# The first three FFN chunks of a decoder layer in another order

### What does this kernel compute?

```python
D_MODEL, BATCH, SEQ, FFN_HIDDEN = 1024, 8, 2048, 2816
...
merged = gate_a * (y_a @ w_a_out) + gate_b * (y_b @ w_b_out)
x = x + merged @ w_o
h2 = rms_norm(x, g_ffn)
x = x + (silu(h2 @ w_ffn_gate) * (h2 @ w_ffn_up)) @ w_ffn_down
gate_p = sigmoid(rms_norm(x, g_ple_gate) @ w_ple_gate + b_ple_gate)
x = x + gate_p * rms_norm(p @ w_ple, g_ple)
return rms_norm(x, g_final)
```

### What does the change do?

The list of the chunks per half step is another. Before, each token half is computed for chunks 1 and 2, then for chunk 0. After, it is computed for chunks 0 and 1, then for chunk 2. The transposes of the third and fourth token tile stay between the two steps of the first half. The order of the weight tiles in their nine slots follows the list. The evictions keep the order 0, 1, 2.

```diff
-HALF_COLS = ((1, 2), (0,))
+HALF_COLS = ((0, 1), (2,))
```

### What does the profiler show before the change?

How to read it: one execution, slowest core, us unless ns; L and a number is a source line. 1 busy time by engine, 2 the same in 40 slices (tenths; PEclk the granted TensorE clock), 3 DMA queues, 4 the chain that set the end, 5 groups by cost and what they waited for, 6 DMA issues and landing times.

```text
span 1194.0 us, 18317 instructions; the slowest of 8 cores (1179.8 to 1194.0 us)
## 1 busy us (share of the span) xinstructions
PE 1011.6 (85%) x5824; PEld 480.0 (40%) x5824; DVE 656.4 (55%) x983; ACT 521.3 (44%) x744; POOL 149.0 (12%) x277
## 2 busy tenths in 40 slices
PE   1627759997858988999989999999999999899994
PEld 1214324543323433445434444464434444544441
DVE  6599647345746453666854545838653463322234
ACT  3646453357543362235674443248652342221133
POOL 7111212110110120010001210000000110000011
PEclk9957879998978998999999999999989999999997
DMA  9996999999986846939875648645434656354321
GB/s 201 199 188 120 136 151 233 240 197 192 185 119 165 234 150 181 277 89 231 206 199 151 212 118 241 229 154 160 140 79 112 196 204 213 126 192 142 105 98 71
DMA packets 85422, 204.08 MB, mean 171 GB/s; under 512 B 33168, under 2 KB 36304, under 8 KB 85328
## 3 DMA queue, kind: packets, MB, share of 16 engines
q1 hardware_dynamic: 73008, 161.57, 43.3%
q0 software_dynamic: 11888, 40.74, 23.9%
q10 hardware_dynamic: 432, 0.59, 0.2%
HBM read 204.54 MB, written 44.83 MB: 209 GB/s over the span
## 4 chain that ended last, share of the span: by engine, by line
PE 56%; DVE 13%; issue 12%; ACT 8%; DMA 7%; SPq 2%; POOL 2%; DVEq 0%; ACTq 0%; POOLq 0%
PE ps L802 30%; PE ps L977 6%; PE ps L950 5%; PE ps L1007 4%; PE ps L987 3%; DVE lcx L1353 2%; PE ps L962 2%; SPq L667 2%; DMA slot<-w_bf 2%; DMA slot<-wall 2%; PE ps L809 2%; DMA u_rows<-w 1%; PE ps L997 1%; DMA x_res<-x 1%; ACT hm L1018 1%
## 5 line engine op out<-in xcount | busy, mean ns | idle before, releaser
L802 PE MATMUL ps<-h,slot 128*128 128x512 bf16 x1216 | 280.4, 390 | 11.9 <-ACT ftmp L1018 8.2
L802 PE MATMUL ps<-hm,slot 128*128 128x512 bf16 x896 | 217.6, 393 | 19.3 <-ACT hm L1018 7.4
L802 PEld LDWEIGHTS ps<-h,slot 128*128 128x128 bf16 x1216 | 120.1, 100 | 164.9 <-issue 32.9
L1489 DVE TENSOR_TENSOR hid<-ftmp,ps 128x512 bf16<-128x512 f32 x88 | 59.3, 683 | 165.9 <-ACT ftmp L1018 113.9
L802 PEld LDWEIGHTS ps<-hm,slot 128*128 128x128 bf16 x896 | 87.8, 100 | 133.5 <-issue 41.2
L977 PE MATMUL ps<-slot,hid 128*128 128x512 bf16 x384 | 87.4, 384 | 3.8 <-DVE hid L1489 3.8
L1018 ACT ACTIVATE hid<-ps,hcol 128x512 f32<-128x512 f32 x58 | 39.4, 685 | 108.5 <-PE ps L802 108.5
L1018 ACT ACTIVATE ftmp<-ps 128x512 f32<-128x512 f32 x88 | 51.2, 597 | 73.9 <-PE ps L802 58.9
L1353 DVE SCALAR_TENSOR_TENSOR lcx<-a2r,colp_sb,lcx 128x512 f32<-128x512 bf16 (+1 forms) x96 | 74.2, 772 | 10.3
L987 PE MATMUL ps<-slot,hid 128*128 128x512 bf16 x320 | 73.7, 384 | 0.0
L720 POOL TENSOR_SCALAR rcol<-stat 128x1 f32<-128x1 f32 x80 | 21.8, 272 | 407.5 <-ACT hid L1144 144.1
(11 more groups left out here) (196 smaller groups left out, 1342.6 us busy)
## 6 DMA issues: line engine op xcount, KB each, us to landing
slot<-w_bf SPq DMA_DIRECT2D x185, 512.0 KB, 5.4
slot<-wall POOLq DMA_DIRECT2D x63, 512.0 KB, 14.3
w_bf<-slot SPq DMA_DIRECT2D x52, 512.0 KB, 9.9
x_res<-x SPq DMA_DIRECT2D x16, 512.0 KB, 10.2
out<-x_res SPq DMA_DIRECT2D x16, 512.0 KB, 3.7
w_bf<-wall POOLq DMA_DIRECT2D x11, 512.0 KB, 21.0
stmp<-x SPq DMA_DIRECT2D x10, 512.0 KB, 7.4
gB<-gains SPq DMA_DIRECT2D x8, 512.0 KB, 6.0
```

Source lines behind the costliest of these rows:

```text
L802: mm = e.matmul(bank, lhsT=w[:, c0 + k * step:c0 + k * step + 128], rhs=rhs(k), start=(k == 0), stop=(k == kt - 1))
L1489: e.tensor_tensor(out=blk(hid, i), in0=F(i % 2), in1=bank_of(("fu", b, i)), op=ALU.mult).then_inc(drained_by(("fu", b, i)), 1)
```

### What were the times without the change?

| | |
|---|---|
| time, median of 3 runs (lowest to highest) | 1199.26 us (1193.31 to 1257.38) |
| span of the profiled execution, slowest core | 1194.0 us |
| spans of the other cores | from 1179.8 us |
| TensorE matmuls busy | 1011.6 us, 85% |
| VectorE busy | 656.4 us, 55% |
| ScalarE busy | 521.3 us, 44% |
| half-token chunk matmuls (L962), duration of one | 0.273 us, 384 of them |
| waits of TensorE just before L962 | 3.2 us (issue) and 1.5 us (ScalarE, transposed tokens) |

### Did it help?

The edit saved 0.54% of the run time.

| | before | after |
|---|---|---|
| time, median of 17 runs each | 1198.98 us | 1193.58 us |
| lowest | 1192.53 us | 1186.92 us |
| ratio after to before | | 0.9946, 95% interval 0.9922 to 0.9971 |
| TensorE, VectorE, ScalarE busy | 1011.6, 656.4, 521.3 us | 999.6, 656.4, 522.1 us |

The kernel became faster by 0.54%, which is 6.5 us of 1199; the interval reaches from 3.5 to 9.4 us. The ratio and its interval leave out the slow executions, in which the cores of one die ran at a lower granted clock, so the ratio is not the quotient of the two medians (0.9955). The lower sum of busy TensorE time is no saving: 5731 matmul records stand in the trace after and 5824 in the one before, so 93 are missing there.

The account below looks back on a forecast made before the run. TensorE was taken as nearly gapless, held by short waits for PSUM banks ScalarE and VectorE had not emptied. Gains of 2.3, 2.3, 0.24 and near nothing made about 5 us of 1199, giving 1194 us, range 1187 to 1202 us.

Parts of the forecast that it names:

- The main cause: First three chunks: evictions of chunks 0 and 1 and the table load fall under chunk 2's matmuls, leaving only chunk 2.
- VectorE's third product: Second block: begins near 550.0 instead of 551.89, when chunk 2's up half is full; convolution and S5 rotation start 1.9 us earlier.
- 2.3 us for the second block: Second block: gain from shorter TensorE waits, 0.62 + 1.18 + 0.5 = 2.3 us.
- 2.3 for the third: Third block: planned like the second, so the same gain of 2.3 us.
- 0.24 for the fourth: Fourth block: TensorE's wait for chunk 0's banks, which chunk 3 uses, goes away, 0.24 us.
- nothing for the first: First block: gain near nothing, because other matmuls stand ahead of chunk 3.
- 0.62 us for the bank of chunk 3: Second block: chunk 3 uses chunk 0's banks and makes TensorE wait 0.62 us, which is to go.
- 1.18 us for the rotation products of the scan: Second block: TensorE's 1.18 us wait for convolution and S5 rotation, covered by their starting 1.9 us earlier.
- 0.52 us for the gates: Second block: most of the 0.52 us wait for the r and i gates is covered, counted as 0.5 us.
- the wait at bank 3: Chunk 0's up half: half pass begins 537.34, reaches it 1.75 us later; bank freed at 538.51, so it should just pass.
- which chunks are full early: Half-token matmuls: chunks 0 and 1 full 3.5 us before chunk 2, half the last two steps' 7.30 us.
- the weights: Only in the bad case: late weights besides a gate-half wait, three blocks losing 1.2 us or more each, about 1204 us.

### Why was the prediction right, and which of its steps were not?

**The main cause.** The gain came from the evictions. The first three FFN chunks are always evicted in the order 0, 1, 2; before, chunk 0 was finished last, so ScalarE idled 4.75 us, loaded its table and then evicted three chunks in a burst while TensorE waited. With the change chunk 0 is finished first, ScalarE idles 1.26 us, and two of the three evictions run under chunk 2's matmuls. VectorE's third product then begins 2.3 us earlier, counted from the first half-token matmul, and the convolution and rotation of the scan behind it move with it. From the first half-token matmul to chunk 7, the second block fell from 31.8 to 29.5 us and the third from 31.6 to 29.2 us. Two experiments show that in these stretches the order of the evictions relative to the matmuls does it. With matmuls and weights as before and only the evictions put in the order of finishing (1, 2, 0), the stretches were 29.0 and 28.7 us. With the change kept and the evictions put in the order 2, 0, 1, they were 32.2 and 32.0 us, and the kernel took 1.0038 of the time before (0.9986 to 1.0091), which shuts out the 0.9946 of the change. In the whole time the first of the two gained nothing that stands clear of the noise: 0.9987 (0.9942 to 1.0033).

**The size.** About 5 us, or 0.4%, was forecast and 1194 us; measured were 1193.58 us and a ratio of 0.9946, and 0.9944 (0.9922 to 0.9967) in a second comparison. The terms were 2.3 us for the second block (measured 2.3), 2.3 for the third (2.4), 0.24 for the fourth (0.4), and nothing for the first (a loss of 0.4). The sum of the four blocks, 4.6 us, lies below the middle of the measured gain of 6.5 us and within its interval of 3.5 to 9.4 us.

In the second block each of the waits that were to vanish did: 0.62 us for the bank of chunk 3, 1.18 us for the rotation products of the scan, and 0.52 us for the gates; so did a fourth of 0.20 us at the gates, which had no term. The match of 2.3 with 2.3 is partly luck. It is a net figure: with only the evictions reordered, where no new wait arises, the same stretch fell by 2.8 us. So the gain was put too low by about 0.4 us, and the wait at bank 3, put at nothing, took about as much back. In the same way VectorE's third product was to begin 1.9 us earlier, at 550.0, when chunk 2 is full. But the half-token matmuls of the kernel before end at 549.02, and the product came 2.3 us earlier, and 2.8 us with only the evictions reordered.

**What failed: the wait at bank 3.** It was said that the half pass, the half-token matmuls of the first three chunks, reaches the up half of chunk 0 1.75 us after its start, so that bank 3 "should just pass". Bank 3 holds the up product of chunk 0, and ScalarE has to empty it of the last scan projection first, which it did 1.17 us after the start of the pass in the kernel before. Eight half-token matmuls stand ahead of the up half, not sixteen, and they take about 0.87 us, half of the 1.75 us of sixteen. TensorE does wait there in the first three blocks. The profile shows 0.28 us of idle time, but the whole half pass grew from 11.7 to 12.1 us, so the cost is 0.4 us in each, some 1.3 us in all. With chunk 1 computed ahead of chunk 0 it went back to 11.7 us.

**What failed: which chunks are full early.** It was said that chunks 0 and 1 are full 3.5 us before chunk 2, half of the 7.30 us that the last half-token matmuls take. Those are 64 matmuls, which are three half steps: chunk 2 first half, chunks 0 and 1 second half, chunk 2 second half. So chunk 0 is full 3.5 us and chunk 1 1.75 us before the end. The result didn't suffer, because the table load and the first eviction fill the time until chunk 1 is full. But it does matter which chunk comes first: with the matmul order 1, 0, 2 the first chunk to be evicted is the second to be finished, ScalarE idles 3.01 us, and the stretch is 30.1 us.

**What the sum left out: the weights.** The change moves the weight tiles along with the matmuls, and I gave this no term. Moving the two apart costs about as much as the change gains, some 5 us. With the new matmul order and the old weight order the kernel took 0.9994 (0.9971 to 1.0017) of the time before, although the second and third block kept their 29.4 and 29.2 us; beside it the change itself took 0.9944. With the new weight order and the old matmul order the kernel took 1.0039 (0.9999 to 1.0079). In both, TensorE waits for weight tiles in the first block: with the new matmul order alone 3.9 to 6.5 us on four of eight cores, and with the new weight order alone 4.9 to 8.7 us on all, against 0.4 to 2.7 us before. In the change the waits were 0 to 4.9 us in one execution and 0 to 2.6 us in another, so only the second kernel stands clear of the scatter; for the first, that the waits are what costs the time is likely and not shown. The DMA engines are as full there in all these kernels (a share of 0.92 to 0.99 from 225 to 285 us, on one core of each). Why a tile lands later when the orders differ isn't settled: the slots of the three chunks are freed in the order of the matmuls and refilled in the order of the weights, and the refills are also held by the copies of the tiles to DRAM, but no run took one of these apart from the other. In the change both orders agree, and the waits were a median of 2.5 us in one execution and 1.3 us in the other, against 1.3 us before.

**On the table load.** It took 1.28 us in every row here. The Trainium skill, "ScalarE: Activation LUTs", section "What ACT_TABLE_LOAD costs", gives about 1.28 us for the load and about 1.38 us more for a drain. The trace agrees with the first figure. It shows no second part: after the change, the load behind the third eviction of the second block (550.63 us) starts 0.02 us after the eviction's end and the next activation follows it 0.02 us later. Here the measurement decides.

### What carries over to other kernels?

Where several chunks are computed together in passes and evicted one after the other, put the evictions in the order in which the chunks are finished; a queue that starts with the one finished last turns idle time into a burst, with a table load at its head. Then check the first bank of the new order against its last user, by counting the instructions ahead of it. When a matmul order changes, move its weight tiles with it: moving one without the other cost about 5 us of 1194 here. A test that moves only one of the two measures the mismatch as well.

### What did the hardware show that I had not expected?

A wait for weights costs more than its own time. In the kernel with the new matmul order and the old weight order, after 6.51 us without a matmul, 32 matmuls of 512 columns took 9.90 us instead of 7.07, 2.8 us more. The granted clock of that core was 1.00 over the 10 us ahead of the wait, 0.50 (1.2 GHz) from 276.65 to 280.00 us, right behind it, and 1.00 (2.4 GHz) again from 283.00 to 286.40 us. From 225 to 285 us its mean was 0.91, and 1.00 on the profiled core of the change in the same comparison.

A longer stretch of one kernel differs from core to core by steps of about 1.6 us. From the first half-token matmul to the down projection, the second block of the change took 97.1 us on one core and 98.8 us on another, with the same waits ahead (0.71, 1.40, 0.76, 1.05 and 1.29 us). This is the last part of it, first of the one core and then of the other. Each line has the start and end, the length, busy times, granted clock, and DMA share and rate; the first holds TensorE alone.

```profile
611.00:629.00 18.00, 17.36 (x116) 1.00 0.51 146
```

```profile
617.00:636.70 19.70, 19.07 (x116) 8.75 (x116) 9.22 (x13) 12.50 (x16) 2.59 (x3) 0.91 0.51 138
```

The second core did the same number of matmuls, 116, with a granted clock of 0.91 in place of 1.00. What sets off the lower clock on one core and not on the other was not tested. A step like this one is nearly as large as the gain of a block (2.3 us), and so the short stretches, which end before it, decide here and not the whole time.
